# A pooling-channel stage in another order: where the last rows are loaded, who splits the first weights, and the turns and score chunks between the projections

## The diff under test

- The last two row tiles (`LATE_ROWS`, n = 15 and 16) are loaded into the two halves of a raw `x` buffer that is free by then, with semaphores of their own, so that their loads no longer wait for a buffer of the three-deep `x_tok` ring. ACT squares both before it splits the first pooling weights, the first of them ahead of `head_norm`; the rounding of the queries follows.
- The low part of the first pooling weights is made by VectorE instead of GpSimd (`u_lo_first`); the second is split ahead of the last keys' work.
- VectorE handles the values of the last group first, ahead of its keys, and the low part of the values ahead of the reciprocal; the maximum of the first chunk comes ahead of the copies of the keys of group 7.
- TensorE transposes the keys of the last groups sooner (`turn_keys`), makes the first chunk inside the first pooling step, before the fourth bank is needed, makes other chunks a step sooner, and turns the maxima (`turn_max`) ahead of the last pooling step instead of behind it.

```diff
@@ -80,6 +80,7 @@
     X_RING, X_PAIRS, T_RING, QU_RING, U_RING = ROUNDED, 4, 3, 4, 4
     TURN_RING = 3
+    LATE_ROWS, LATE_ROOM = NKT - 2, 2 * (X_PAIRS - 1)
     OWN_PARTS, PART = 4, KT // 4
@@ -209,11 +210,12 @@
         x_in = [sem(f"p_x_in{j}") for j in range(X_PAIRS)]
         tok_in = [sem(f"p_tok_in{j}") for j in range(T_RING)]
+        late_in = [sem(f"p_late_in{j}") for j in range(NKT - LATE_ROWS)]
         qu_in = [sem(f"p_qu_in{j}") for j in range(QU_RING)]
...
         wkv_scaled, wkv_hi_done, wkv_lo_done = sem("p_wkv_scaled"), sem("p_wkv_hi_done"), sem("p_wkv_lo_done")
         wq_hi_done, wq_lo_done, q_used = sem("p_wq_hi_done"), sem("p_wq_lo_done"), sem("p_q_used")
-        u_hi_done, u_lo_done, u_used = sem("p_u_hi_done"), sem("p_u_lo_done"), sem("p_u_used")
+        u_hi_done, u_lo_first, u_lo_done, u_used = sem("p_u_hi_done"), sem("p_u_lo_first"), sem("p_u_lo_done"), sem("p_u_used")
         x_hi_done, x_lo_even, x_lo_odd = sem("p_x_hi_done"), sem("p_x_lo_even"), sem("p_x_lo_odd")
@@ -271,6 +273,9 @@
             return slice(p * OWN, p * OWN + (META if i == 1 else OWN))
 
+        def token_room(n):
+            return m.w_raw[:, n - LATE_ROWS + LATE_ROOM, :] if n >= LATE_ROWS else x_tok[:, n % T_RING, :]
+
         def own(t):
@@ -362,8 +367,10 @@
 
             def load_qu(w):
-                if w >= 3 * QU_RING:
-                    sp.wait_ge(u_lo_done, w - 3 * QU_RING + 1)
+                if w == 3 * QU_RING:
+                    sp.wait_ge(u_lo_first, 1)
+                elif w > 3 * QU_RING:
+                    sp.wait_ge(u_lo_done, w - 3 * QU_RING)
                 elif w >= KT:
@@ -378,9 +385,13 @@
             def load_tokens(n):
                 t, r = TILES[n], width(TILES[n])
-                if n >= T_RING:
+                if n >= LATE_ROWS:
+                    sp.wait_ge(x_lo_even, X_PAIRS)
+                    sp.wait_ge(x_lo_odd, X_PAIRS)
+                elif n >= T_RING:
                     sp.wait_ge(ss_done, n - T_RING + 1)
-                sp.dma_start(x_tok[0:r, n % T_RING, :], a["x_tok"][t * P:t * P + r]).then_inc(tok_in[n % T_RING], 16)
+                sp.dma_start(token_room(n)[0:r], a["x_tok"][t * P:t * P + r]).then_inc(late_in[n - LATE_ROWS] if n >= LATE_ROWS
+                                                                                       else tok_in[n % T_RING], 16)
 
@@ -448,6 +459,7 @@
             sp.wait_ge(x_lo_even, REST)
             sp.wait_ge(x_lo_odd, REST)
+            sp.wait_ge(ss_done, NKT)
             sp.wait_ge(q_post, CT)
@@ -572,19 +584,18 @@
                     pool.wait_ge(rope_in[2], 16)
                     gains(1, CT + 9, CT + NKT)
+                if i == PAIRS - 1:
+                    split_u(1)
                 key_add(i)
...
                     split_x(tiles(i + 2)[1])
                 key_scale(i)
-                if i == PAIRS - 2:
-                    split_u(0)
                 if i + 1 < PAIRS:
                     fill(i + 1)
-            split_u(1)
             for k in range(2, KT):
                 split_u(k)
             pool.wait_ge(kv_done, NKT)
-            pool.wait_ge(u_lo_done, KT)
+            pool.wait_ge(u_lo_done, KT - 1)
             pool.memset(k_one[HD:HD + 1].bitcast(F32), 1.0).then_inc(ones_set, 1)
@@ -641,13 +652,14 @@
 
             def pool_input(k):
-                pe.wait_ge(u_lo_done, k + 1)
+                pe.wait_ge(u_lo_done, k) if k else pe.wait_ge(u_lo_first, 1)
                 if k == 0:
...
                 for f in range(GROUPS):
                     if k == 0 and f == GROUPS - 1:
+                        first_chunk(0)
                         pe.wait_ge(kv_read, PAIRS)
@@ -896,26 +908,25 @@
                     turn_q(0, 0)
                 keys_values(i, 1)
+            turn_keys(PAIRS - 2)
             first_tail()
-            turn_keys(PAIRS - 2)
             pool_input(0)
-            first_chunk(0)
             pool_input(1)
+            turn_keys(PAIRS - 1)
             first_chunk(1)
             pool_input(2)
-            turn_keys(PAIRS - 1)
             first_chunk(2)
             pool_input(3)
             first_chunk(3)
+            first_chunk(4)
             pool_input(4)
-            first_chunk(4)
             first_chunk(5)
+            first_chunk(6)
             pool_input(5)
-            first_chunk(6)
             first_chunk(7)
             pool_input(6)
+            turn_max(0, 0)
             pool_input(7)
-            turn_max(0, 0)
             for s in range(STEPS):
@@ -983,8 +994,8 @@
 
             def square(n):
-                r, x = width(TILES[n]), x_tok[:, n % T_RING, :]
-                act.wait_ge(tok_in[n % T_RING], 16 * (n // T_RING + 1))
+                r, x = width(TILES[n]), token_room(n)
+                act.wait_ge(late_in[n - LATE_ROWS], 16) if n >= LATE_ROWS else act.wait_ge(tok_in[n % T_RING], 16 * (n // T_RING + 1))
                 act.activation(x[0:r], x[0:r], ACT.Square, accum_out=ss[0:r, n:n + 1]).then_inc(ss_done, 1)
@@ -1127,22 +1138,26 @@
                 if i + 2 < PAIRS:
                     split_x(tiles(i + 2)[0])
+                if i == PAIRS - 2:
+                    square(2 * i + 1)
+                if i == PAIRS - 1:
+                    split_u(1)
                 head_norm(i)
                 if i + 2 < PAIRS:
                     split_x(tiles(i + 2)[1])
-                if i == PAIRS - 2:
-                    q_high(0, 0)
-                    split_u(0)
-                if i + 1 < PAIRS:
+                if i < PAIRS - 2:
                     square(2 * i + 1)
+                if i < PAIRS - 1:
                     square(2 * i + 2)
                     deviations(i + 1)
+                if i == PAIRS - 2:
+                    split_u(0)
+                    q_high(0, 0)
                 if i == FIRST:
...
                     act.wait_ge(rsb_done, 1)
                     act.copy(rs_b[:], ps[:, NORMS, 0:XO]).then_inc(rsb_copied, 1)
-            split_u(1)
             for k in range(2, KT):
@@ -1262,6 +1277,7 @@
             def values_high(i):
                 dve.wait_ge(rs_done, i + 1)
+                dve.wait_ge(k_sq_done, i + 1)
                 for j, t in enumerate(tiles(i)):
@@ -1286,6 +1302,12 @@
                 dve.tensor_tensor(m.k_st[HD:P, :, keys(i)], ps[0:HD, KTURN + i % 2, :].rearrange("p (g n) -> p g n", g=KV)[:, :, 0:w],
                                   m.k_st[0:HD, :, keys(i)].bitcast(F32), ALU.subtract).then_inc(k_lo_done, 1)
+
+            def split_u(k):
+                w = KT + k
+                dve.wait_ge(u_hi_done, k + 1)
+                dve.tensor_tensor(wu_lo[k % U_RING], qu_raw[:, w % QU_RING, :], wu_hi[k % U_RING].bitcast(F32),
+                                  ALU.subtract).then_inc(u_lo_first, 1)
 
@@ -1485,16 +1507,25 @@
             for i in range(FIRST, PAIRS):
                 if i == PAIRS - 1:
+                    split_u(0)
                     first_tail_maximum()
+                    values_high(i)
                 key_mults(i)
                 key_sums(i)
-                values_high(i)
+                if i < PAIRS - 1:
+                    values_high(i)
                 if i + 2 < PAIRS:
                     split_x(tiles(i + 2)[0])
-                key_reciprocal(i)
-                key_hi(i - 2)
+                if i < PAIRS - 1:
+                    key_reciprocal(i)
+                    key_hi(i - 2)
                 values_low(i)
-                key_lo(i - 2)
+                if i < PAIRS - 1:
+                    key_lo(i - 2)
+                else:
+                    key_hi(i - 2)
+                    key_lo(i - 2)
+                    key_reciprocal(i)
                 if i in (FIRST, FIRST + 2):
@@ -1502,9 +1533,9 @@
                 if i + 1 < PAIRS:
                     norms(i + 1)
+            first_chunk_maximum(0)
             key_hi(PAIRS - 2)
             key_lo(PAIRS - 2)
-            first_chunk_maximum(0)
             first_chunk_maximum(1)
             key_hi(PAIRS - 1)
             key_lo(PAIRS - 1)
```

## The computation

```python
h = rmsnorm(h_res, norm_mix[l])
proj = h @ w_in[l]
q = proj[..., :D_ATTN]                                  # 512 channels
k = proj[..., D_ATTN:D_ATTN + D_KV]                     # 128
v = proj[..., D_ATTN + D_KV:D_ATTN + 2 * D_KV]          # 128
u = proj[..., D_ATTN + 2 * D_KV:]                       # 512: the pooling channels
q = apply_axial_rope(rmsnorm(q, q_norm[l]), cos, sin)
k = apply_axial_rope(rmsnorm(k, k_norm[l]), cos, sin)
attn = rmsnorm(gqa_bidirectional(q, k, v), attn_out_norm[l])
pool = rmsnorm(multiscale_pool(u, w_pool[l]), pool_scale[l])
h_res = h_res + jnp.concatenate([attn, pool], -1) @ w_out[l]
h = rmsnorm(h_res, norm_ffn[l])
gu = h @ w_ffn_in[l]
h_res = h_res + (jax.nn.silu(gu[..., :D_FF]) * gu[..., D_FF:]) @ w_ffn_down[l]
return rmsnorm(h_res, norm_final)[:, N_META:]
```

## The kernel as it stood

| what | value |
|---|---|
| time, median of 3 runs (lowest to highest) | 446.83 us (446.23 to 448.04) |
| the profiled execution: its own time, its span | 447.32 us, 445.0 us |
| spans of the 8 cores | 440.8 to 445.1 us |
| TensorE matmul busy (PE) | 416.4 us, 94% |
| VectorE (DVE), ScalarE (ACT), GpSimd (POOL) busy | 66%, 57%, 39% |
| the chain that ended last | PE 73%, DVE 9%, DMA 5%, ACT 5%, issue 4%, POOL 2% |
| granted TensorE clock over the span, all cores | 0.980 to 0.986 |

### Its profile

The page is one execution under the profiler, slowest core; times in us unless marked ns, Lnnn a source line. Parts: engine busy times, 40 slices in busy tenths (PEclk is TensorE's granted clock), DMA queues, the critical chain, the costliest instruction groups (busy, mean ns, idle before and its releaser), DMA issues.

```text
span 445.0 us, 7387 instructions; the slowest of 8 cores (440.8 to 445.1 us)
## 1 busy us (share of the span) xinstructions
PE 416.4 (94%) x2864; PEld 372.6 (84%) x2864; DVE 293.7 (66%) x430; ACT 253.5 (57%) x424; POOL 173.3 (39%) x153
## 2 busy tenths in 40 slices
PE   1988999788999999998998999999999999999994
PEld 1457999677777777765897999999999999999993
DVE  3658799576875788658799655555555555555542
ACT  2458767535878878799747544444444444444441
POOL 0037886474568669457642211121121121112101
PEclk9999999969999999999999999999999999999996
DMA  7779999549100000001446455555555555552002
GB/s 184 252 218 305 331 320 281 174 115 306 55 1 1 0 1 1 0 1 48 144 136 196 130 201 186 180 176 178 192 183 186 190 190 189 176 175 77 1 1 94
DMA packets 21074, 64.27 MB, mean 144 GB/s; under 512 B 3088, under 2 KB 3984, under 8 KB 20144
## 3 DMA queue, kind: packets, MB, share of 16 engines
q1 hardware_dynamic: 21040, 63.81, 45.3%
HBM read 62.75 MB, written 1.05 MB: 143 GB/s over the span
## 4 chain that ended last, share of the span: by engine, by line
PE 73%; DVE 9%; DMA 5%; ACT 5%; issue 4%; POOL 2%; SPq 0%; ACTq 0%; DVEq 0%; POOLq 0%
PE ps L70 16%; PE ps L72 16%; PE ps L71 16%; PE ps L663 3%; PE ps L768 3%; PE ps L781 3%; PE ps L769 3%; PE ps L783 3%; PE ps L782 3%; PE ps L742 3%; DMA ws_raw<-in_x_rest 2%; ACT rounded L65 2%; DMA q_raw<-in_w_kv 2%; DMA qu_raw<-in_w_qu 1%; ACT x_tok L988 1%
## 5 line engine op out<-in xcount | busy, mean ns | idle before, releaser
L627 POOL TENSOR_TENSOR silu<-silu,rs 128x256 f32<-128x256 f32 x22 | 31.3, 1421 | 152.9 <-ACT silu L1182 152.9
L337 POOL TENSOR_TENSOR p_lo<-probs,p_hi 128x512 fp32r<-128x512 f32 x32 | 43.0, 1348 | 34.3 <-ACT p_hi L65 33.7
L1024 ACT ACTIVATE probs<-ps 128x512 f32<-128x512 f32 (+1 forms) x68 | 40.8, 600 | 20.9 <-PE ps L769 20.1
L65 ACT ACTIVATE rounded<-ws_raw 128x1024 fp32r<-128x1024 f32 x33 | 34.7, 1055 | 30.3 <-PE ps L72 26.5
L65 ACT ACTIVATE p_hi<-probs 128x512 fp32r<-128x512 f32 (+1 forms) x68 | 42.4, 628 | 0.0
L337 DVE TENSOR_TENSOR p_lo<-probs,p_hi 128x512 fp32r<-128x512 f32 (+1 forms) x36 | 29.3, 819 | 19.1 <-ACT p_hi L65 19.0
L65 ACT ACTIVATE k_st<-ws_raw 128x1024 fp32r<-128x1024 f32 x19 | 20.1, 1057 | 24.7 <-PE ps L72 24.7
L65 ACT ACTIVATE v_lo<-ws_raw 128x1024 fp32r<-128x1024 f32 x18 | 19.0, 1056 | 23.5 <-PE ps L72 23.5
L1389 DVE TENSOR_TENSOR k_st<-ws_raw,k_st 128x1024 fp32r<-128x1024 f32 x19 | 23.2, 1224 | 13.3 <-ACT k_st L65 13.3
L70 PE MATMUL ps<-wkv_hi,rounded 128*128 128x256 f32 x112 | 32.0, 286 | 0.0
L1389 DVE TENSOR_TENSOR rounded<-ws_raw,rounded 128x1024 fp32r<-128x1024 f32 x18 | 23.1, 1286 | 13.2 <-ACT rounded L65 13.2
(11 more groups left out here) (263 smaller groups left out, 1502.5 us busy)
## 6 DMA issues: line engine op xcount, KB each, us to landing
ws_raw<-in_w_stream SPq DMA_DIRECT2D x74, 512.0 KB, 3.4
x_tok<-in_x_tok SPq DMA_DIRECT2D x16, 512.0 KB, 8.2
ws_raw<-in_x_rest SPq DMA_DIRECT2D x7, 1024.0 KB, 9.8
qu_raw<-in_w_qu SPq DMA_DIRECT2D x16, 256.0 KB, 6.4
x_own<-in_x_own SPq DMA_DIRECT2D x4, 288.0 KB, 8.7
q_raw<-in_w_kv SPq DMA_DIRECT2D x2, 512.0 KB, 8.2
out_x<-y_out SPq DMA_DIRECT2D x3, 256.0 KB, 2.4
rope<-in_rope SPq DMA_DIRECT2D x1, 512.0 KB, 11.3
```

Source lines behind the costliest of these rows:

```text
L65: return act.activation(hi, src, ACT.Copy, scale=scale)
L337: subtract(p_lo[0:r, n % RING, :], probs[0:r, n % P_RING, :], p_hi[0:r, n % RING, :].bitcast(F32), ALU.subtract).then_inc(pool_lo_done if ...
L627: pool.tensor_tensor(silu[:, f % 2, :], silu[:, f % 2, :], rs2[:], ALU.mult).then_inc(scaled_done, 1)
L1024: act.activation(probs[0:r, n % P_RING, :], ps[0:r, 4 + (g + kt) % 2, :], ACT.Exp, scale=SCALE).then_inc(exp_done, 1)
```

## Timing with the edit

Change in run time: -1.2%.

| | before | changed |
|---|---|---|
| median (lowest to highest), 4 runs each on one chip | 447.44 us (446.23 to 448.52) | 441.90 us (441.32 to 442.29) |
| ratio, 95% interval | | 0.9878 [0.9854, 0.9901] |
| span of the slowest core, profiled execution | 445.1 us | 440.0 us |
| first exponential of attention, mean of 8 cores (latest) | 110.02 us (112.25) | 105.74 us (106.96) |

A forecast was written before the change was run, and what follows sets the result against it. TensorE was taken to bound the kernel before and behind this stage, and to wait for values inside it. The terms 2.1 + 1.7 + 0.8 + 0.7 - 0.6 - 0.7 = 4.0 us gave 442.8 us, range 441.3 to 445.0.

The forecast's parts named there:

- Faster: Whole kernel: chance 0.85 of being faster by over 0.5%, 0.12 of staying within 0.5%, 0.03 of being slower.
- attention would simply start earlier: Behind the pooling stage: nothing is added to TensorE's work, so attention starts earlier.
- The wait for the last values: TensorE's idle time before the fourth bank: 2.69 us falls to 0.6, a gain of 2.1 us.
- The clock: Behind the wait for the last values: granted clock, averaging 0.74 over 6.5 us, should stay up, a gain of 1.7 us.
- The wait for `q_lo`: TensorE, 0.78 us: hidden by turning the maxima before the last pooling step, counted as 0.8 us.
- The reason given for the earlier norm, the earlier loads: Before the last values: last row loads and the weight loads behind them freed by about 4 us, bringing the norm forward.
- The norm ready ahead of the keys' last matmul: End of the keys: last norm ready before their last matmul, so VectorE needs about 2 us less to release the bank.
- half a microsecond of the wait for the values: TensorE, before the fourth bank: the first chunk fills half a microsecond of what remains of the wait.
- the wait for a maximum: TensorE in the pooling stage: the 0.68 us wait goes, counted as 0.7 us.
- new waits: Subtracted: 0.6 us for other waits for maxima as chunks come closer, 0.7 for small waits on weights' low parts.
- The sum, 4.0 us forecast: Whole kernel: 2.1 + 1.7 + 0.8 + 0.7 - 0.6 - 0.7 = 4.0 us gained, or 442.8 us.
- The forecast way to lose, the last x pair held back by the rows' loads: Last keys: row loads steal bandwidth, TensorE starves 2 to 3 us, clock falls, about 448 us; chance of slower 0.03.

## Review

### Why the prediction was right, and where it was not

The main cause of the 5.5 us: TensorE stood still between the keys and attention for work that other engines did in an unfortunate order, and then ran part of the stage at half clock. ACT had the split of the first pooling weights ahead of the last two squares of rows, waited for the weights (1.77 us on the slowest core) and so delivered the norm of the last rows, which scales the last values, late; VectorE and TensorE then did their parts in orders that added waits for values, maxima and `q_lo`. The stage from the last keys' matmul to the first exponential fell from 26.2 to 21.7 us in the mean of the eight cores (4.5 us), and on the longest core from 28.6 to 22.0. The rest of the program kept its length: from the first exponential to the end it took 332.9 us in the mean before and 333.2 after. Of the 4.5 us, ACT's new order alone in the old kernel brought 1.5, the earlier loads on top of it 0.85, and the rest of the change, mainly the orders on VectorE and TensorE, 2.2.

- **Faster, and that attention would simply start earlier: right.** Nothing was added to TensorE, and no later stage gave the time back.
- **The wait for the last values, forecast to shrink from 2.69 to 0.6 us: right in size**, 0.63 on the slowest core and 0.63 to 0.64 on all.
- **The clock, forecast to stay up and give 1.7 us: right in kind, too large in size.** Before, the windows behind the wait show 0.50 on all eight cores, the lower of the clock's two levels (1.2 of 2.4 GHz); after, 1.00 throughout. Filling the wait of the old kernel with useless matmuls, and changing nothing else, kept it at 1.00 on every core and made that kernel 1.5 us faster (ratio 0.9967 [0.9949, 0.9986]), so the slow clock was a cost of its own. The two levels are also what the Trainium skill names in "TensorE: Matmul & The Clock Gate", part "Part 1: The HAM clock gate"; the trace agrees, with windows at 0.50 and 1.00. Not all of the slow clock was visible loss: at full clock a wait of 0.62 us for a maximum on VectorE appeared. Outside its waits TensorE took 21.7 us of the stage before on the slowest core and 20.7 after: 1.0 us, not 1.7.
- **The wait for `q_lo`, 0.78 us, hidden by turning the maxima ahead of the last pooling step: right.** It is gone, and it came back in full where TensorE's old order was put back.
- **The reason given for the earlier norm, the earlier loads: wrong as the main cause.** The prediction read the chain as: late row load, late weight load, late norm, all freed by about 4 us. But the norm was late because ACT, which takes its instructions in program order, had the split of the weights ahead of the last two squares and waited there 1.77 us for the weights' transfer, while the first of the two row tiles had been there for about 3 us (landed at 79.6 us, ACT idle from 82.5 to 84.3). With the loads put back in their old place and all else changed, the kernel still took 0.9909 [0.9867, 0.9951] of the time before, and on five of eight cores the stage was the changed kernel's, 21.5 to 21.6 us. ACT's order alone, in the old kernel, made it 1.7 us faster (1.0 to 2.4), and brought the last norm from 2.3 us behind the end of the keys' matmuls to 0.1 us ahead of it in the mean of the cores. And the loads did not come 4 us sooner: the first weights were issued 3.9 us sooner in the mean of the cores but landed 1.1 us sooner (on the slowest core 4.6 and 1.5 us). With ACT's new order the loads insure: without them a late row tile holds up the rounding of the queries on some cores (2.03 us of idle on the worst). The early loads with ACT's old order were not run, so what they would bring alone is open; from the landing times it is at most about 1.5 of ACT's 1.77 us on the slowest core, an estimate.
- **The norm ready ahead of the keys' last matmul: on five of eight cores.** There it came 0.2 to 0.9 us ahead; on the slowest core it came 0.3 us behind, at 84.8 us.
- **The orders on VectorE and TensorE were under-rated.** The prediction gave them the wait for `q_lo` (0.8), half a microsecond of the wait for the values and the wait for a maximum (0.7), and took 1.3 us off the sum for new waits. On the slowest core the new waits came to 0.41 us ahead of a transpose, none for the weights' low parts, and the wait for a maximum shrank to 0.24. With either order put back alone the stage was longer by 1.1 us (TensorE's) or 1.0 us (VectorE's) on the five or six cores that agree to 0.03 us; together they account for the 2.0 us by which the changed kernel's stage is shorter than with ACT's order and the loads alone.
- **The sum, 4.0 us forecast and 5.5 measured.** It was built from one core. That core's stage went from 26.1 to 22.0 us, 4.1, close to the sum, but in part by luck: its waits shrank by 3.1 us, where the terms without the clock come to 2.3, and the remaining 1.0 us stands against 1.7 for the clock, so two errors cancel. Its span fell by 5.1 us, since in these executions its keys also ended 0.6 us sooner and the work behind the stage took 0.4 us less. And the time is that of the slowest core: in the same profile two other cores were equally slow at the end with a worse stage, 28.6 and 28.1 us: there TensorE waited also for the first weights' low part (2.16 and 1.30 us), and the clock stayed low longer (0.55 to 0.58 over 6.5 us instead of 0.74). The change made all eight cores alike, 21.5 to 22.0 us, so it cut the spread from 3.8 to 0.5 us as well as the mean. The spans say the same: in the profiled pair the mean core gained 4.0 us and the slowest 5.1. In eleven later executions of the kernel before, the slowest core took 2.8 us longer than the mean of 442.9; in the four of the changed kernel 1.2 longer than 438.7. Looking at every core's span and clock before summing would have shown that several cores stood side by side.
- **The forecast way to lose, the last x pair held back by the rows' loads: hardly there.** ACT waited for it 1.96 instead of 1.46 us on the slowest core, and the keys ended 0.3 us later in the mean of the cores, less than the 1.0 us by which that mean differs between the eight kernels profiled.

What stays open: how much of the loads' part is in the measured time, 0.5 us in the mean stage beside 1.4 between two ratios whose intervals overlap; and what the loads would bring without ACT's new order.

### What to carry to other kernels

When an engine that takes its work in program order waits for a transfer, look at what stands behind that instruction: moving ready work ahead of it may bring what an earlier transfer was meant to. Read when a transfer lands, not only when it is issued: here 3.9 us at the issue were 1.1 at the landing. Price a change that acts on waits on every core, by the longest, since the gain of making cores alike comes on top of the mean. And a short idle time of TensorE costs more than its length if the clock falls behind it, 1.5 us of the time here by the run that filled the wait with useless matmuls; useful work put there, as the change does with a score chunk, also takes its own time out of the wait. The Trainium skill, "Perfetto Trace Analysis", section "Optimization Strategy", says to find the gaps on the limiting engine in its own regime and then what blocks them; here TensorE's gaps were the right place to look, 3.1 of the 4.1 us on the slowest core, but what first blocked them was an instruction's place more than the transfer.

### What the runs showed of the hardware

The length of an idle time did not tell whether the clock would fall. It fell to 0.50 behind every wait for the last values in the kernel before (1.99 to 2.69 us). With only ACT's order changed, a core that waited 2.43 us and then 1.34 us kept a mean clock of 1.00 over the stage, while others with waits of 1.59 and 0.18, or 1.40 and 0.56 us, had 0.93 and 0.87, and one with 1.44 us alone had 0.93. A load that was issued sooner did not land sooner by as much: the first pooling weights took 4.9 us from issue to landing on the slowest core before and 8.0 us where they were issued 4.6 us sooner, among the loads of rows. And the stage repeats closely from core to core, to 0.03 us over five or six of the eight in the changed kernel and in the two with one order put back; each core that differs from these by 0.4 us or more shows an additional wait.
